# A decoder trunk's expert gates in two float16 parts instead of three bfloat16 parts

### What is the reference?

```python
def peer_ffn(x, w_q, sub_keys, u_tab, v_tab):
    q = (x @ w_q).reshape(B, S, PEER_HEADS, 2, PEER_HALF)
    s = jnp.einsum('bshcd,hckd->bshck', q, sub_keys)
    top_s, top_i = lax.top_k(s, PEER_TOPK)
    ...
    expert = (i1 * PEER_NKEYS + i2).reshape(B, S, PEER_HEADS * PEER_TOPK)
    gates = jax.nn.softmax(best_s, axis=-1).reshape(B, S, PEER_HEADS * PEER_TOPK)
    ...
        u = u_tab[e_c]
        h = jax.nn.gelu(jnp.einsum('bcd,bced->bce', x_c, u), approximate=False)
        return jnp.einsum('bce,bced->bcd', g_c * h, v_tab[e_c])
```

### What does the change do?

A gate, multiplied by 2 to the 15th, is rounded to float16; what the rounding left is the second float16 part. The product of gates and h is divided by the same power, in the multiply that was there already. One-hots, indices and key blocks become float16 too. Storage keeps its addresses.

```diff
-PARTS = 3
+PARTS = 2
+GATE_UNIT = 2.0 ** 15
...
-DVE_STEPS = 465
+DVE_STEPS = 459
...
-            return (place("onehots" + name, [P, GROUP, 3 * SEG], bf16, at=at + 3072),
-                    place("gated" + name, [P, PARTS, GROUP, SEG], bf16, at=at))
+            return (place("onehots" + name, [P, GROUP, 3 * SEG], f16, at=at + 3072),
+                    place("gated" + name, [P, PARTS, GROUP, SEG], f16, at=at))
...
-        i_t = place("i_t", [P, SEQ, 3, 2], bf16, at=x_at + 6144)
-        gate_rest = place("gate_rest", [P, PARTS - 1, P], at=x_at)
+        i_t = place("i_t", [P, SEQ, 3, 2], f16, at=x_at + 6144)
...
-        key_block = place("key_blocks", [P, 5, SEG], bf16)
-        gate_part = place("gate_part", [P, GROUPS, PARTS, GROUP, 2], bf16)
+        key_block = place("key_blocks", [P, 5, SEG], f16)
+        gate_part = place("gate_part", [P, GROUPS, PARTS, GROUP, 2], f16)
...
-                    left = bank[t][:, 2 * P:3 * P]
-                    for part in range(PARTS):
-                        by_group = left.rearrange("p (g t) -> p g t", t=GROUP)
-                        last = vec.tensor_copy(
-                            gate_part[:, groups, part, :, :],
-                            by_group[:, :, :, None].to_broadcast([P, P // GROUP, GROUP, 2]))
-                        if part == PARTS - 1:
-                            last.then_inc(*tables.one)
-                            break
-                        step(last)
-                        step.settle()
-                        step(vec.tensor_tensor(
-                            gate_rest[:, part, :].rearrange("p (g t) -> p g t", t=GROUP), by_group,
-                            gate_part[:, groups, part, :, 0], ALU.subtract))
-                        step.settle()
-                        left = gate_rest[:, part, :]
+                    gates = bank[t][:, 2 * P:3 * P].rearrange("p (g t) -> p g t", t=GROUP)
+                    twice = gates[:, :, :, None].to_broadcast([P, P // GROUP, GROUP, 2])
+
+                    step(vec.tensor_scalar(gate_part[:, groups, 0, :, :], twice, GATE_UNIT, None,
+                                           ALU.mult))
+                    step.settle()
+                    vec.scalar_tensor_tensor(gate_part[:, groups, 1, :, :], twice, GATE_UNIT,
+                                             gate_part[:, groups, 0, :, :], ALU.mult,
+                                             ALU.subtract).then_inc(*tables.one)
...
-                pairs = [P, 3, GROUP, SEG // 2, 2]
+                pairs = [P, PARTS, GROUP, SEG // 2, 2]
...
-                    vec.tensor_tensor(here, src.rearrange("p (t b) -> p b t", b=SEG), here,
-                                      ALU.mult).then_inc(*w_done.one)
+                    vec.scalar_tensor_tensor(here, src.rearrange("p (t b) -> p b t", b=SEG),
+                                             1.0 / GATE_UNIT, here, ALU.mult, ALU.mult)\
+                       .then_inc(*w_done.one)
```

More of the change, by code:

```diff
@@ L154, in build @@
 def build(nc, x_in, stream, keys_t, conv_p, ln_p, rope, causal, x1_dram, out):
-    f32, f32r, u32, bf16 = (mybir.dt.float32, mybir.dt.float32r, mybir.dt.uint32,
-                            mybir.dt.bfloat16)
+    f32, f32r, u32, bf16, f16 = (mybir.dt.float32, mybir.dt.float32r, mybir.dt.uint32,
+                                 mybir.dt.bfloat16, mybir.dt.float16)
     ALU, ACT = mybir.AluOpType, mybir.ActivationFunctionType
@@ L167, in place @@
         def place(name, shape, dt=f32, at=None):
-            size = int(np.prod(shape[1:])) * (2 if dt == bf16 else 4)
+            size = int(np.prod(shape[1:])) * (2 if dt in (bf16, f16) else 4)
             if at is None:
@@ L189, in build @@
         iota = place("iota", [P, P])
-        key_block = place("key_blocks", [P, 5, SEG], bf16)
-        gate_part = place("gate_part", [P, GROUPS, PARTS, GROUP, 2], bf16)
-        used[0] += 128
+        key_block = place("key_blocks", [P, 5, SEG], f16)
+        gate_part = place("gate_part", [P, GROUPS, PARTS, GROUP, 2], f16)
+        used[0] += 1152
         xt_at = used[0]
```

### Where does the old version spend its time?

The page is one execution under the profiler, slowest core; times in us unless marked ns, Lnnn a source line. Parts: engine busy times, 40 slices in busy tenths (PEclk is TensorE's granted clock), DMA queues, the critical chain, the costliest instruction groups (busy, mean ns, idle before and its releaser), DMA issues.

```text
span 1867.2 us, 38417 instructions
## 1 busy us (share of the span) xinstructions
PE 1853.6 (99%) x12928; PEld 1588.0 (85%) x12928; DVE 1464.6 (78%) x2588; ACT 966.3 (52%) x1597; POOL 309.9 (17%) x269
## 2 busy tenths in 40 slices
PE   9999999999999999999999999999999999999998
PEld 8789988888888888888887898888888888888887
DVE  8869999788888888544498799988888788884445
ACT  4655566555554444445546555655555544444554
POOL 0000000000004332455400000000000042335553
PEclk9999999999999999999999999999999999999999
DMA  8444655444454455655574446554454445556553
GB/s 259 145 159 170 202 180 194 166 170 167 158 169 169 165 172 172 242 191 191 169 214 146 169 160 203 180 198 162 165 172 161 166 169 169 168 173 243 191 192 123
DMA packets 95966, 333.08 MB, mean 178 GB/s; under 512 B 11680, under 2 KB 16032, under 8 KB 95648
## 3 DMA queue, kind: packets, MB, share of 16 engines
q1 hardware_dynamic: 88992, 317.51, 50.5%
q10 hardware_dynamic: 6912, 14.77, 2.5%
HBM read 328.20 MB, written 4.03 MB: 178 GB/s over the span
## 4 chain that ended last, share of the span: by engine, by line
PE 96%; DVE 3%; issue 1%; ACT 1%; POOL 0%; DVEq 0%; ACTq 0%; POOLq 0%
PE bank L1688 24%; PE bank L1437 15%; PE bank L1439 14%; PE bank L1438 14%; PE bank L1687 10%; PE bank L1708 5%; PE bank L1393 2%; PE bank L1395 2%; PE bank L1394 2%; PE bank L1690 1%; PE bank L1509 1%; DVE top_index_u L1085 1%; PE bank L1655 1%; PE bank L1382 0%; PE bank L1414 0%
## 5 line engine op out<-in xcount | busy, mean ns | idle before, releaser
L811 DVE TENSOR_TENSOR lo<-raw,hi 128x1024 fp32r<-128x1024 f32 x600 | 745.7, 1244 | 220.9 <-ACT hi L467 219.7
L467 ACT ACTIVATE hi<-raw 128x1024 fp32r<-128x1024 f32 x600 | 632.9, 1056 | 436.7 <-PE bank L1439 390.8
L1688 PE MATMUL bank<-xt,hi 128*128 128x512 f32 x1920 | 662.6, 397 | 0.0
L445 POOL TENSOR_TENSOR w_split<-h,w_split 128x256 fp32r<-128x256 f32 x256 | 307.7, 1203 | 1540.3 <-ACT w_split L747 1118.4
L1687 PE MATMUL bank<-xt,lo 128*128 128x256 f32 x1680 | 468.2, 279 | 0.0
L1437 PE MATMUL bank<-hi,w_split 128*128 128x512 f32 x1024 | 402.1, 393 | 0.0
L1688 PEld LDWEIGHTS bank<-xt,hi 128*128 128x128 f32 x1920 | 345.6, 188 | 64.1
L1439 PE MATMUL bank<-hi,w_split 128*128 128x512 f32 x1024 | 398.9, 390 | 0.0
L1438 PE MATMUL bank<-lo,w_split 128*128 128x512 f32 x1024 | 398.3, 389 | 0.0
L1687 PEld LDWEIGHTS bank<-xt,lo 128*128 128x128 f32 x1680 | 316.5, 188 | 10.8
L707 ACT ACTIVATE h<-bank 128x256 f32 (+1 forms) x240 | 92.4, 385 | 319.6 <-PE bank L1688 319.6
(11 more groups left out here) (201 smaller groups left out, 1793.4 us busy)
## 6 DMA issues: line engine op xcount, KB each, us to landing
raw<-in_stream SPq DMA_DIRECT2D x600, 512.0 KB, 3.4
shifted_u<-x_kept ACTq DMA_DIRECT2D x16, 142.0 KB, 5.2
ln_g<-in_ln_p ACTq DMA_DIRECT2D x4, 512.0 KB, 7.1
ln_b<-in_ln_p ACTq DMA_DIRECT2D x4, 512.0 KB, 8.5
keys_sb<-in_keys_t ACTq DMA_DIRECT2D x2, 1024.0 KB, 4.7
x_kept<-x ACTq DMA_DIRECT2D x4, 512.0 KB, 4.8
x<-x_kept ACTq DMA_DIRECT2D x4, 512.0 KB, 6.2
shifted_u<-x_kept ACTq DMA_DIRECT2D x8, 130.0 KB, 4.9
```

Source lines behind the costliest of these rows:

```text
L445: nc.gpsimd.tensor_tensor(ws[:, j, 1, :], h[:, ds(i * (RING * SEQ) + j * SEQ, SEQ)], ws[:, j, 0, :].bitcast(f32), ALU.subtract).then_inc(* ...
L467: nc.scalar.activation(hi[:, j, :], raw[:, j, :], ACT.Copy).then_inc(*hi_done.one)
L811: vec.tensor_tensor(lo[:, j, :], raw[:, j, :], hi[:, j, :].bitcast(f32), ALU.subtract).then_inc(*lo_done[j].one)
L1688: last = mm(dst[:, :], w_hi, both, start=k == 0, stop=k == KC - 1)
```

### What were the times without the change?

| what | before |
|---|---|
| time, median of 3 (lowest to highest) | 1868.92 us (1868.62 to 1871.38) |
| the profiled execution's span | 1867.2 us |
| TensorE matmul (PE) busy | 1853.6 us, 99% of the span |
| VectorE (DVE) busy | 1464.6 us, 78% |
| ScalarE (ACT) busy | 966.3 us, 52% |
| gate matmuls (L1708) | 3072 |
| granted TensorE clock, 360 to 560 us | 1.00 |
| DMA engines busy, 360 to 560 us | 0.49 |

### Faster or slower?

The edit saved 1.6% of the run time.

The changed kernel takes 1838.65 us (median of 4 runs, 1838.61 to 1839.08) against 1869.08 us before: 30.4 us less, ratio 0.9837 with a 95% interval of 0.9825 to 0.9848.

The account below looks back on a forecast made before the run. The prediction took TensorE to bound the two gate-making stages, with VectorE in slack. Only the removed matmuls counted: 1868.9 - 30.1 = 1838.8 us, range 1834.0 to 1844.0.

Parts of the forecast that it names:

- 30.1 us were forecast: Gate stages of both layers, on TensorE: a third of the gate matmuls gone, 0.235 us a group over 128 groups.
- The price of one matmul: Gate matmuls on TensorE, two groups in a row: 24 matmuls take 0.705 us, 29.4 ns each.
- The strongest way to a slower kernel: VectorE's tables: float16 goes at the float32 subtraction's pace, some 20 us more, 1889 us; chance of slower by over 0.2% 0.03.
- The multiply with the scalar factor: VectorE's last multiply gains a scalar factor and should stay near 0.685 us; saved work and idle time leave room for more.
- the shorter table: VectorE's gated table falls from 1536 to 1024 elements, an estimated 0.63 us from 0.945 us, twice a turn.
- The step that was off: VectorE beside TensorE in the gate stages: 2 us idle a turn, so some 0.6 us of saved work adds no gain.

### Why the time came out as forecast, and where the account was off

**The main cause.** The change takes 1024 of 3072 gate matmuls off TensorE, which is busy for 99% of the span and carries the chain of waits. They follow each other every 29.4 ns, so 30.1 us were forecast and 30.4 us measured (1869.08 to 1838.65 us). With the third matmul put back into the changed kernel it took 1867.56 us, not to be told from the kernel before; with the third matmul left out of the kernel before, still bfloat16 and with VectorE's old work, it took 1842.56 us. And with only one matmul per token left, the changed kernel took 1810.11 us, another 28.5 us for another 1024 matmuls.

**The price of one matmul.** A matmul of the group is 193 ns long in the trace, but 24 fill only 0.705 us: the price is the distance between starts. It held in float16, 29.7 ns by 32 matmuls in 0.95 us. The Trainium skill, "TensorE: Matmul & The Clock Gate", section "Back-to-back issue gap", gives N / 2.4 + 2.5 ns for an isolated matmul of N columns at the full clock, an estimate of 29.2 ns for the 64 columns here; the trace, with a granted clock of 1.00 in these stretches, agrees. The same section says that in a stream of weight loads and matmuls this counts too little at small N; this stream loads weights ahead of every matmul and still keeps 29.4 ns, and the measurement decides.

**VectorE's pace in float16.** The strongest way to a slower kernel was that float16 tables would go at the pace of float32. They do not: the one-hot table of 1536 elements takes 949 ns in float16 and 948 ns in bfloat16, against 1219 ns for 1024 elements of the float32 subtraction. The Trainium skill, "VectorE: DVE Perf Modes", section "Mode 2×_1P — pack two bf16 into one 32-bit read", asks for a 16-bit type, which float16 is too; these rows agree. The multiply with the scalar factor stayed at 686 ns, as forecast; the shorter table took 681 ns where 630 ns were estimated by its length. Its 512 elements fewer saved 266 ns, 0.52 ns each, so by an estimate from these two rows some 150 ns of either table do not go with the length.

**The step that was off.** The prediction put the whole gain on TensorE and gave VectorE's savings no worth, as VectorE idles 2 us a turn. In the steady turns that is so: VectorE idles 16.7 us in 100 after the change, waiting for the gate matmuls, and with two matmuls a later turn of the U stage took 12.19 us with the longer table and with the shorter. But the slack of a turn says nothing of the few places where a stage of gates begins. There TensorE waits for the second group's table, and that wait grows when the matmuls ahead of it are fewer. With the longer table it was 2.1 us in all with three matmuls and 3.0 us with two, in either number format; with the shorter table 0.6 us with three, 1.1 us with two and 1.5 us with one. With the longer table two matmuls instead of three shorten the stretch of gates, from first to last start, from 391.8 to 377.4 us in each layer and in either format: 28.8 us, not the 30.1 of their pace, and 0.9 us of what is missing is the longer wait. The shorter table brings the stretch to 376.4 us: another 2.0 us, where the prediction had nothing. Between the two stretches the kernel is 1.1 us slower, mostly by a wait that was not forecast (told next), and 0.7 us are gained at the start and the end: 30.4 us in all. That the forecast came within 0.3 us is luck, as small errors of opposite sign met. By medians of whole runs the shorter table is worth some 3 us, but the intervals overlap, and those times hold the unforecast wait too.

**What was not forecast at all.** The second layer's convolution now waits 1.0 us for the transfer of its shifted input; before the change TensorE did not wait there. With two matmuls that wait was 0.6, 1.0, 1.9 and 3.5 us in four kernels that differ only on VectorE and in the number format. It does not follow the number of matmuls: with the third put back, and with only one left, the second layer had no such wait. It follows the slowest of the twelve transfers there, which took 7.9, 9.1, 9.9 and 10.9 us from issue to landing in those four kernels and at most 7.0 us in the three without the wait. The change does not touch these transfers. What makes one slower was not tried and stays open. A long wait costs twice: in the execution with 3.5 us, bfloat16 with two matmuls and the longer table, the granted clock behind it fell to 0.50, and 64 matmuls took 4.96 us instead of 3.66. That was the slowest of that kernel's four executions, so its median gain of 26.1 us says less of the matmuls than the stretches do.

### What carries over to other kernels?

Where one engine is busy throughout and carries the chain, price a removed instruction by the distance between starts in its stream, not by its length: here 29.4 ns against 193 ns. Slack of another engine, read in a steady stretch, does not cover the entry into the stretch: look there for waits that are few and short but lie on the path. And to hold a cause, take the counted thing away alone and put it back alone; the two figures here, 26.1 us away and 28.9 us back, are not the 30.4 us of the whole change, and what is missing has to be looked for stage by stage.

### What was not expected of the hardware?

In the V stage GpSimd makes parts of the gated h beside VectorE, and in some turns the saving on a table there moved to another instruction. The timeline of the kernel before, 635 to 660 us:

```profile
643.18 0.76 POOL L445 TENSOR_TENSOR w_split<-h,w_split 128x256 fp32r<-128x256 f32 x1 [1.84 <-ACT w_split L740]
...
643.27 1.49 DVE L1271 TENSOR_TENSOR gated_2v<-onehots_2v,gate_part 128x1536 bf16<-128x1536 bf16 x1
...
644.68 1.21 DVE L811 TENSOR_TENSOR lo<-raw,hi 128x1024 fp32r<-128x1024 f32 x1
```

And of the kernel after:

```profile
643.30 1.33 POOL L445 TENSOR_TENSOR w_split<-h,w_split 128x256 fp32r<-128x256 f32 x1 [1.87 <-ACT w_split L740]
...
643.35 0.68 DVE L1264 TENSOR_TENSOR gated_2v<-onehots_2v,gate_part 128x1024 f16<-128x1024 f16 x1
...
643.95 1.76 DVE L811 TENSOR_TENSOR lo<-raw,hi 128x1024 fp32r<-128x1024 f32 x1
```

In this turn the table became 0.81 us shorter, more than its length explains, the subtraction behind it 0.55 us longer and GpSimd's own instruction 0.57 us longer: 2.70 us for table and subtraction before, 2.44 us after. Between 595 and 715 us all 9 of these tables took 1.49 us before, against 0.95 us beside no GpSimd instruction. After the change 6 of 10 took 1.24 us, still 0.55 us more than alone; in the other four the table took 0.68 us and the subtraction behind it 1.76 us. Each time one of the two is slow, and each slow one began while a GpSimd instruction ran; of the subtractions that were running already when GpSimd's began, some 20 in each kernel, none was slowed. It cost TensorE nothing: a turn of the V stage went from 12.42 to 11.95 us, 0.47 us less, and one of the U stage from 12.65 to 12.19 us, 0.46 less. Why the table is slowed in one turn and the subtraction in the next was not tried.
